# Token tiles split on GpSimd, gate products in one fp32r pass, gate and mask steps moved by one or two chunks

## The chip, the cores and the metric

One Trainium2 chip, all 8 cores, one launch; the cores don't talk to each other. The metric is the time of the slowest core in microseconds, the median over runs.

## What is computed

One inference layer of a hybrid decoder, d_model 2048, on 512 prompt tokens and 8 sequences with 4 new tokens each. In short:

```
proj = rmsnorm(x) @ w_in            # q, k, v, r, a_lr (16 columns), cb, cc, ch, cu, cv
loga = log_sigmoid(a_lr @ w_a2 + b_a) / 16
o    = gated linear attention(q, k, v, loga)    # S_t = diag(a_t) S_(t-1) + k_t v_t, o_t = q_t S_t
o_gla  = rmsnorm(o) * gla_g * silu(r)
o_conv = cb * conv3(cc * ch)
o_cm   = gelu(cu) * (causal 128x128 mixing of layernorm(gelu(cv)))
h = x + concat(o_gla, o_conv, o_cm) @ w_out
y = rmsnorm(h + swiglu(rmsnorm(h)))             # hidden width 5632
```

Outputs are y for both kinds of tokens and the new states of attention, convolution and chunk mixing. All data is fp32. The a_lr and w_a2 line is what the gate products compute.

## The kernel before, in words

Each core owns 64 prompt tokens and one 4-token sequence, 68 rows, and holds the whole x for what the attention state needs of earlier tokens. To keep fp32 accuracy with TensorE's faster fp32r format every matrix is split in a high part (the value cast to fp32r) and a low part (value minus high part), and a product is three passes: high by high, low by high, high by low (`three`, L432 to L434 when profiled).

All weights stream through the core as **chunks** of 128 x 1024 floats (512 KB; two k tiles by 512 columns), 384 of them, in the order of BLOCKS (L60): k (chunks 0 to 7), cv (8 to 15), q (16 to 23), cc (24 to 31), ch (32 to 39), cb, cu, v0, v1, r0, r1, the output projection, the gate and up matrices and the down matrix. For each chunk SP issues the DMA into a raw buffer, ScalarE casts it to w_hi (L1076), VectorE subtracts to w_lo (L1510), and TensorE multiplies. The order is written out by hand on each engine:

- TensorE runs the chunks in order; the dictionary `before` (L605) lists tasks that stand ahead of a chunk.
- ScalarE and VectorE run cast or low part of chunk c and then the tasks that `at(c, ...)` put there (L1009 to L1060 and L1437 to L1500).
- w_hi and w_lo are rings of RING = 4: the cast of chunk c waits until TensorE has used chunk c - 4 (L1075).
- SP loads as far ahead as raw buffers allow: 5 at first, 2 and 2 more in the q and cc blocks, 8 more (`room`) as `a_times_x` is done with the token tiles that lie in the same memory, and 8 (`late`) in v1 and r0. A buffer is free when VectorE has made the low part of its chunk. `raw_slots` (L79) plans this from AX_FIRST.
- GpSimd issues the small loads, builds the decay masks ufac and mfac and zeroes atk (L365 to L426); after its glag load (L412) it has only DMAs to issue.

The parts around the change:

**Gates.** TensorE's `low_rank` (ahead of chunk 8) makes a_lr transposed in banks 6 and 7, 32 rows: high and low weights stacked. ScalarE's `gates_out` (L741, at chunk 11) copies both halves to `alr` and frees the banks. `low_rank_gate(i)` (L488) multiplies 128 tokens of alr by wa2, both fp32, into bank 6 or 7 in turn; products 0 and 1 stand ahead of chunk 9, 2 and 3 ahead of chunk 12, 4 (the four new tokens) ahead of chunk 14. VectorE's `gate_pre(i)` (L1187) adds the bias into `loga` and frees the bank, at chunks 12, 12, 14, 14, 16. ScalarE's `log_sigmoid_exp` (Abs, Exp) stands at 13, 15, 16 and `log_sigmoid_ln` at 16, 17, 17. VectorE's `gate_log` stands at chunk 17 three times, then loga_hi and loga_lo split the result, and TensorE's `short_decays` (L499, ahead of chunk 20) and `decays` use it.

**Statistics.** At chunk 11 ScalarE squares the token tiles, and `own_std` and `token_std` take square roots (with a load of the Sqrt table) that VectorE's `tok_rstd` and `own_rstd` invert.

**A times x.** TensorE's `attention` (ahead of chunk 32) makes the scores at0 and at1; VectorE's `attention` (L1270) masks and scales them into atk at chunk 35, `atk_hi` and `atk_lo` split it at 36. `a_times_x(k)` (L550), k = 0 to 15, stands ahead of chunk AX_FIRST + k = 37 + k and multiplies token tile k by atk in 12 steps; it needs x_tok's tile k split in xt_h (a ring of XT = 4, `x_tile_hi`, L810, on ScalarE) and xt_l (`x_tile_lo`, L1139, on VectorE). These two are put at chunks 32, 33, 34, 37 and then AX_FIRST + k. `cm_masks` (L1157) applies a mask to the chunk-mixing weights at chunk 13; they are first used in block v0.

## Time and profile before

| | us |
|---|---|
| median of 3 runs | 711.01 (710.85 to 711.72) |
| profiled execution | 716.33 |
| its span, slowest core (core 5) | 714.5 |
| spans of the 8 cores | 707.4 to 714.5 |
| busy: PE 666.9, DVE 553.9, ACT 500.5, POOL 31.9 | of 714.5 |
| DMA: 214.69 MB, mean 300 GB/s | |

PE is TensorE, PEld its weight loads, DVE VectorE, ACT ScalarE, POOL GpSimd, SP the engine that issues the weight DMAs. Times count from the start of the span. The busy time of PE is modelled at its ends and says little about how well it is used; the steps from one start to the next say more. TensorE's granted clock is 1.00 (2.4 GHz) in every stretch that is discussed here.

### The profile page before, as it was taken

The numbers are of one execution on the slowest core, as the hardware profiler recorded it, in microseconds if no ns is written. First come the engines' busy times: TensorE is split into PE (matmuls) and PEld (weight loads), VectorE is DVE, ScalarE is ACT, GpSimd is POOL, SyncE is SP. The second block draws the span as 40 slices with busy tenths as digits, with TensorE's granted clock in tenths as the row PEclk, the third lists the DMA queues.
The fourth block names the chain that finished last, engine by engine and source line by source line (L and its number), as shares of the span: only waits on it lengthen the run. The fifth ranks groups of instructions, "written<-read, shape, count | busy, mean of one in ns | idle before, by whom it ended". The sixth has DMA issues, their size and how long they took to land.

```text
span 714.5 us, 8981 instructions; the slowest of 8 cores (707.4 to 714.5 us)
## 1 busy us (share of the span) xinstructions
PE 666.9 (93%) x3290; PEld 427.0 (60%) x3290; DVE 553.9 (78%) x610; ACT 500.5 (70%) x615; POOL 31.9 (4%) x42
## 2 busy tenths in 40 slices
PE   3999979999999999999999999999999999898995
PEld 3998546688797455656656544555455554454553
DVE  4543677987798699989988877878787786877785
ACT  4567587877757878897777656766666666666574
POOL 0142700000000000000000000000000000000000
PEclk9999999999999999999999999999999999999999
DMA  8997459988899999999999999999999999999971
GB/s 239 308 309 221 134 161 282 306 272 277 264 280 281 335 322 319 332 338 332 344 333 335 337 333 335 337 340 340 333 334 337 339 338 339 339 339 333 341 261 41
DMA packets 39684, 214.69 MB, mean 300 GB/s; under 512 B 4899, under 2 KB 4916, under 8 KB 22218
## 3 DMA queue, kind: packets, MB, share of 16 engines
q1 hardware_dynamic: 37600, 206.11, 87.7%
q0 software_dynamic: 1888, 7.95, 4.0%
q8 instruction: 26, 0.43, 0.3%
q10 hardware_dynamic: 152, 0.06, 0.1%
q14 instruction: 18, 0.15, 0.1%
HBM read 212.93 MB, written 1.16 MB: 300 GB/s over the span
## 4 chain that ended last, share of the span: by engine, by line
PE 38%; DMA 38%; DVE 13%; ACT 7%; issue 3%; SPq 0%; ACTq 0%; DVEq 0%
DMA raw<-w_gu_in 21%; DMA raw<-w_down_in 15%; PE bank L432 12%; PE bank L433 11%; PE bank L434 11%; DVE w_lo L1510 10%; ACT w_hi L1076 4%; DMA raw<-w_in_in 1%; ACT L710 1%; PE bank L483 1%; ACT log_terms L710 1%; PE bank L484 1%; DVE early L1205 0%; PE bank L440 0%; PE bank L441 0%
## 5 line engine op out<-in xcount | busy, mean ns | idle before, releaser
L1510 DVE TENSOR_TENSOR w_lo<-raw,w_hi 128x1024 fp32r<-128x1024 f32 x119 | 143.7, 1229 | 54.8 <-ACT w_hi L1076 52.2
L1076 ACT CAST w_hi<-raw 128x1024 fp32r<-128x1024 f32 x119 | 121.4, 1047 | 56.7 <-DMA raw<-w_gu_in 14.7
L432 PE MATMUL bank<-w_hi,hn 128*68 128x512 f32 x352 | 140.9, 400 | 11.2 <-DVE w_lo L1510 10.1
L433 PE MATMUL bank<-w_hi,hn 128*68 128x512 f32 x352 | 138.4, 393 | 0.0
L434 PE MATMUL bank<-w_lo,hn 128*68 128x512 f32 x352 | 138.3, 393 | 0.0
L1510 DVE TENSOR_TENSOR w_lo<-raw_room,w_hi 128x1024 fp32r<-128x1024 f32 x94 | 111.9, 1221 | 31.0 <-ACT w_hi L1076 29.6
L1076 ACT CAST w_hi<-raw_room 128x1024 fp32r<-128x1024 f32 x94 | 95.6, 1049 | 36.6 <-DMA raw_room<-w_gu_in 13.4
L1510 DVE TENSOR_TENSOR w_lo<-raw_late,w_hi 128x1024 fp32r<-128x1024 f32 x81 | 96.8, 1222 | 24.0 <-ACT w_hi L1076 21.8
L1076 ACT CAST w_hi<-raw_late 128x1024 fp32r<-128x1024 f32 x81 | 83.0, 1048 | 37.8 <-DMA raw_late<-w_gu_in 16.9
L432 PEld LDWEIGHTS bank<-w_hi,hn 128*68 128x68 f32 x352 | 48.5, 138 | 61.5 <-DVE w_lo L1510 25.0
L432 PE MATMUL bank<-w_hi,hid_h 128*68 128x512 f32 x176 | 70.7, 401 | 8.7 <-DVE w_lo L1510 8.5
L434 PE MATMUL bank<-w_lo,hid_h 128*68 128x512 f32 x176 | 69.2, 393 | 0.0
L433 PE MATMUL bank<-w_hi,hid_l 128*68 128x512 f32 x176 | 69.2, 393 | 0.0
L434 PEld LDWEIGHTS bank<-w_lo,hn 128*68 128x68 f32 x352 | 48.5, 138 | 32.6
L433 PEld LDWEIGHTS bank<-w_hi,hn 128*68 128x68 f32 x352 | 48.6, 138 | 26.6
L1510 DVE TENSOR_TENSOR w_lo<-raw_partner,w_hi 128x1024 fp32r<-128x1024 f32 x46 | 54.9, 1222 | 12.4 <-ACT w_hi L1076 11.0
L1510 DVE TENSOR_TENSOR w_lo<-early,w_hi 128x1024 fp32r<-128x1024 f32 x44 | 52.6, 1222 | 11.8 <-ACT w_hi L1076 10.8
L1076 ACT CAST w_hi<-raw_partner 128x1024 fp32r<-128x1024 f32 x46 | 47.0, 1048 | 19.8 <-PE bank L434 8.4
L1076 ACT CAST w_hi<-early 128x1024 fp32r<-128x1024 f32 x44 | 44.8, 1047 | 20.0 <-PE bank L434 7.5
L432 PE MATMUL bank<-w_hi,own 128*70 128x512 f32 x128 | 51.4, 401 | 6.6 <-DVE w_lo L1510 6.6
L434 PE MATMUL bank<-w_lo,own 128*70 128x512 f32 x128 | 50.3, 393 | 0.0
L433 PE MATMUL bank<-w_hi,own 128*70 128x512 f32 x128 | 50.2, 393 | 0.0
(239 smaller groups left out, 977.4 us busy)
## 6 DMA issues: line engine op xcount, KB each, us to landing
raw<-w_in_in SPq DMA_DIRECT2D x50, 512.0 KB, 7.9
raw_late<-w_gu_in SPq DMA_DIRECT2D x23, 1024.0 KB, 21.1
raw_room<-w_gu_in SPq DMA_DIRECT2D x23, 1024.0 KB, 21.4
raw<-w_gu_in SPq DMA_DIRECT2D x22, 1024.0 KB, 21.7
raw_room<-w_down_in SPq DMA_DIRECT2D x11, 1024.0 KB, 21.6
raw_late<-w_down_in SPq DMA_DIRECT2D x11, 1024.0 KB, 21.7
early<-w_gu_in SPq DMA_DIRECT2D x10, 1024.0 KB, 21.2
raw_partner<-w_gu_in SPq DMA_DIRECT2D x10, 1024.0 KB, 21.1
```

Of the source, the lines that this page charges most:

```text
L432: pe.matmul(out, op_h, mv_h, start=first, stop=False)
L433: pe.matmul(out, op_l, mv_h, start=False, stop=False)
L434: return pe.matmul(out, op_h, mv_l, start=False, stop=last)
L483: pe.matmul(banks[6 + a][0:2 * RANK, 0:HALF], both, x_hi[:, k, cols], start=k == 0, stop=False)
L484: last = pe.matmul(banks[6 + a][0:2 * RANK, 0:HALF], both, x_lo[:, k, cols], start=False, stop=k == KT - 1)
L710: return nc.scalar.activation(out, x, func, **kw)
L1076: nc.scalar.copy(w_hi[:, c % RING, :, :].rearrange("p k f -> p (k f)"), w[:, 0:CK * W])\
L1510: v.tensor_tensor(w_lo[:, c % RING, :, :].rearrange("p k f -> p (k f)"), w[:, 0:CK * W], f32(w_hi[:, c % RING, :, :].rearrange("p k f -> p ...
```

## The change

GpSimd takes over both halves of the tile split. The gate weights are stacked six times (96 rows): wa_hl holds the cast in rows 0 to 63 and the low part in rows 64 to 95; alr holds high, low, high, so that one fp32r pass sums high by high, low by high and high by low. The fifth product writes 68 rows. Products 2 and 3 move from ahead of chunk 12 to ahead of chunk 10, product 4 from 14 to 12; gate_pre from 14, 14, 16 to 13, 13, 15; the first gate_log from 17 to 16; cm_masks from 13 to 32; attention on VectorE from 35 to 34, atk_hi and atk_lo from 36 to 35; a_times_x and everything timed by AX_FIRST one chunk forward. gates_out stands ahead of the square roots at chunk 11. Where wa2 lay in ccb it now lies in its own view of the same memory, and wa_hl over gvp.

```diff
 X_PARTS = ((6, 10), (10, 14), (14, KT), (0, 6))
-AX_FIRST = FIRST["ch"] + 5
+AX_FIRST = FIRST["ch"] + 4
...
         wal_h, wal_l = wal_hl[:, :, 0, :], wal_hl[:, :, 1, :]
-        alr = sb("alr", [2 * RANK, TA])
+        alr = sb("alr", [6 * RANK, TA], F32R)
         prod = sb("prod", [P, 4, TW])
...
         gcv = sb("gcv", [TO, 512])
+        wa_hl = over(0, "wa_hl", [6 * RANK, 512])
         gvp = sb("gvp", [TW, 512])
...
         lnb = sb("lnb_s", [TO, 512])
+        wa2 = over(0, "wa2", [6 * RANK, 512], F32)
         ccb = sb("ccb", [TO, 512])
...
         y_out = E[0:TW, E_LOGA:E_LOGA + D]
-        b_a, wa2 = ex[:, 1, :], ccb[0:2 * RANK]
+        b_a = ex[:, 1, :]
         glag = ex[:].rearrange("p i f -> p (i f)")[0:TW]
...
                 g.dma_start(x_tok[:, k0:k1], t["x_tiles"][:, k0:k1]).then_inc(load[f"xtok{i}"], 16)
-            g.dma_start(wa2, t["w_a2"]).then_inc(load["wa2"], 16)
+            g.dma_start(wa2[:], t["w_a2"]).then_inc(load["wa2"], 16)
             g.dma_start(b_a, t["b_a"].partition_broadcast(P)).then_inc(load["ba"], 16)
...
             g.dma_start(glag, t["gla_g"].partition_broadcast(TW)).then_inc(load["glag"], 16)
+            for i in range(NT):
+                g.wait_ge(load[f"xtok{i}"], 16)
+            g.wait_ge(s["ms_done"], ms_n(f"e{HEADS - 1}"))
+            g.wait_ge(s["ss_tok"], 2 * NT + 2)
+            for k in range(KT):
+                tile = AX_TILES[k]
+                if k >= XT:
+                    g.wait_ge(s["ms_done"], ms_n(f"ax{k - XT}"))
+                g.tensor_copy(xt_h[:, k % XT], x_tok[:, tile]).then_inc(s["xt_hi"], 1)
+                g.wait_ge(s["xt_hi"], k + 1)
+                g.tensor_tensor(xt_l[:, tile], x_tok[:, tile], f32(xt_h[:, k % XT]), ALU.subtract).then_inc(s["xt_lo"], 1)
             g.wait_ge(s["ms_done"], ms_n(f"ax{KT - 1}"))
...
                 if i == 0:
-                    pe.wait_ge(s["alr_out"], 1)
-                    pe.wait_ge(load["wa2"], 16)
+                    pe.wait_ge(s["alr_out"], 2)
+                    pe.wait_ge(s["wa_lo"], 1)
                 if i < NT:
                     bank = take_ms(f"loga{i}")
-                    pe.matmul(bank[:, :], alr[:, i * P:(i + 1) * P], wa2, start=True, stop=True).then_inc(s["ms_done"], 1)
+                    pe.matmul(bank[:, :], alr[:, i * P:(i + 1) * P], wa_hl[:], start=True, stop=True).then_inc(s["ms_done"], 1)
                 else:
                     bank = take_ms("logas")
-                    pe.matmul(bank[C:TW, :], alr[:, TP:TA], wa2, start=True, stop=True).then_inc(s["ms_done"], 1)
+                    pe.matmul(bank[0:TW, :], alr[:, TP - C:TA], wa_hl[:], start=True, stop=True).then_inc(s["ms_done"], 1)
...
                 FIRST["cv"] + 1: [lambda: low_rank_gate(0), lambda: low_rank_gate(1)],
-                FIRST["cv"] + 4: [lambda: low_rank_gate(2), lambda: low_rank_gate(3)],
-                FIRST["cv"] + 6: [lambda: low_rank_gate(4)],
+                FIRST["cv"] + 2: [lambda: low_rank_gate(2), lambda: low_rank_gate(3)],
+                FIRST["cv"] + 4: [lambda: low_rank_gate(4)],
                 FIRST["q"] + 4: [short_decays],
...
                 for a in range(2):
-                    nc.scalar.copy(alr[:, a * HALF:(a + 1) * HALF], banks[6 + a][0:2 * RANK, 0:HALF]).then_inc(s["alr_done"], 1)
-                    act.wait_ge(s["alr_done"], a + 1)
-                    act.nop().then_inc(ms_free[a], 1)
-                act.nop().then_inc(s["alr_out"], 1)
+                    for r in (0, 4 * RANK):
+                        nc.scalar.copy(alr[r:r + 2 * RANK, a * HALF:(a + 1) * HALF], banks[6 + a][0:2 * RANK, 0:HALF])\
+                            .then_inc(s["alr_done"], 1)
+            def gate_weights_hi():
+                act.wait_ge(load["wa2"], 16)
+                nc.scalar.copy(wa_hl[:], wa2[:]).then_inc(s["wa_hi"], 1)
...
                 nc.scalar.copy(atk_h[:, 2 * j:2 * j + 2, :], atk[:, 2 * j:2 * j + 2, :]).then_inc(s["atk_hi"], 1)
-            def x_tile_hi(k):
-                part = [i for i, (k0, k1) in enumerate(X_PARTS) if k0 <= AX_TILES[k] < k1][0]
-                act.wait_ge(load[f"xtok{part}"], 16)
-                if k == 0:
-                    act.wait_ge(s["ms_done"], ms_n(f"e{HEADS - 1}"))
-                if k >= XT:
-                    act.wait_ge(s["ms_done"], ms_n(f"ax{k - XT}"))
-                nc.scalar.copy(xt_h[:, k % XT], x_tok[:, AX_TILES[k]]).then_inc(s["xt_hi"], 1)
...
             at(9, own_squares)
+            at(11, gate_weights_hi)
+            at(11, gates_out)
             at(11, own_std)
             at(11, token_std, 4, slice(0, 4))
-            at(11, gates_out)
             at(FIRST["cv"] + 5, log_sigmoid_exp, 0)
...
             at(FIRST["v0"], ln_std)
-            for k in range(KT):
-                at((FIRST["ch"], FIRST["ch"] + 1, FIRST["ch"] + 2, FIRST["ch"] + 5)[k] if k < XT else AX_FIRST + k, x_tile_hi, k)
-            at(FIRST["ch"] + 4, atk_hi, 0)
-            at(FIRST["ch"] + 4, atk_hi, 1)
+            at(FIRST["ch"] + 3, atk_hi, 0)
+            at(FIRST["ch"] + 3, atk_hi, 1)
             for k in range(KT):
...
-            def x_tile_lo(k):
-                dve.wait_ge(s["xt_hi"], k + 1)
-                tile = AX_TILES[k]
-                v.tensor_tensor(xt_l[:, tile], x_tok[:, tile], f32(xt_h[:, k % XT]), ALU.subtract).then_inc(s["xt_lo"], 1)
             def partner_sum():
...
                     v.tensor_copy(kT[:, h, a * HALF:(a + 1) * HALF], banks[2 * h + a][:, 0:HALF]).then_inc(free, 1)
+            def gate_weights_lo():
+                dve.wait_ge(s["wa_hi"], 1)
+                rows = slice(4 * RANK, 6 * RANK)
+                v.tensor_tensor(wa_hl[rows], wa2[rows], f32(wa_hl[rows]), ALU.subtract).then_inc(s["wa_lo"], 1)
+            def gates_lo():
+                for a in range(2):
+                    cols = slice(a * HALF, (a + 1) * HALF)
+                    dve.wait_ge(s["alr_done"], 2 * a + 2)
+                    v.tensor_tensor(alr[2 * RANK:4 * RANK, cols], banks[6 + a][0:2 * RANK, 0:HALF],
+                                    f32(alr[0:2 * RANK, cols]), ALU.subtract).then_inc(s["alr_out"], 1)
+                    dve.wait_ge(s["alr_out"], a + 1)
+                    dve.nop().then_inc(ms_free[a], 1)
...
             at(10, k_out)
+            at(11, gate_weights_lo)
             at(11, tok_sum)
+            at(11, gates_lo)
             at(11, tok_rstd, 1, slice(0, 4))
             at(11, own_rstd)
-            for i, c in enumerate((4, 4, 6, 6, 8)):
+            for i, c in enumerate((4, 4, 5, 5, 7)):
                 at(FIRST["cv"] + c, gate_pre, i)
-            at(FIRST["cv"] + 5, cm_masks)
-            at(FIRST["q"] + 1, gate_log, 0)
+            at(FIRST["ch"], cm_masks)
+            at(FIRST["q"], gate_log, 0)
             at(FIRST["q"] + 1, gate_log, 1)
...
             at(FIRST["cu"] + 7, norm_stats)
-            for k in range(KT):
-                at((FIRST["ch"], FIRST["ch"] + 1, FIRST["ch"] + 2, FIRST["ch"] + 5)[k] if k < XT else AX_FIRST + k, x_tile_lo, k)
-            at(FIRST["ch"] + 3, attention, 0)
-            at(FIRST["ch"] + 3, attention, 1)
-            at(FIRST["ch"] + 4, atk_lo, 0)
-            at(FIRST["ch"] + 4, atk_lo, 1)
+            at(FIRST["ch"] + 2, attention, 0)
+            at(FIRST["ch"] + 2, attention, 1)
+            at(FIRST["ch"] + 3, atk_lo, 0)
+            at(FIRST["ch"] + 3, atk_lo, 1)
             at(FIRST["v0"] + 2, sampled_attention)
...
             "vecs": vecs, "wal": cols["alr"].reshape(KT, P, RANK).transpose(1, 0, 2).reshape(P, -1),
-            "w_a2": np.concatenate([a["w_a2"][0][:, dk]] * 2), "b_a": a["b_a"][0][dk],
+            "w_a2": np.concatenate([a["w_a2"][0][:, dk]] * 6), "b_a": a["b_a"][0][dk],
             "tab": tab,
...
```

## Rows read from the trace of the kernel before

**Rows 1.** Windows of core 5: window, its length, busy of each engine, clock, DMA share, GB/s

```profile
60.00:100.00 40.00, 35.93 (x172) 22.08 (x171) 22.84 (x29) 30.30 (x40) 17.13 (x12) 1.00 0.46 128
...
140.00:220.00 80.00, 80.00 (x524) 68.27 (x523) 66.26 (x110) 57.54 (x89) 2.40 (x5) 1.00 0.86 265
...
400.00:680.00 280.00, 261.29 (x1094) 142.06 (x1092) 218.89 (x197) 183.91 (x196) 0.00 (x0) 1.00 1.00 337
```

**Rows 2.** The chain that ended last: start, length, what

```profile
390.03 21.86 DMA raw<-w_gu_in
```

**Rows 3.** Timeline of PE: start, length, what, [idle before, releaser]

```profile
69.86 1.98 PE L494 MATMUL bank<-ccb,alr 32*128 32x512 f32 x4
...
93.92 0.45 PE L432 MATMUL bank<-w_hi,own 128*70 128x512 f32 x1 [1.19 <-DVE w_lo L1510]
...
98.16 0.45 PE L432 MATMUL bank<-w_hi,own 128*70 128x512 f32 x1 [2.63 <-DVE w_lo L1510]
...
100.43 0.45 PE L432 MATMUL bank<-w_hi,own 128*70 128x512 f32 x1 [0.68 <-DVE w_lo L1510]
...
101.66 0.40 PE L434 MATMUL bank<-w_lo,own 128*70 128x512 f32 x1
101.89 0.39 PE L507 MATMUL bank<-u_fac,loga_h 128*64 128x512 f32 x1
```

**Rows 4.** Timeline of ACT, 66 to 93 us

```profile
66.15 1.28 ACT L710 ACT_TABLE_LOAD   x1
...
67.67 0.84 ACT L744 COPY alr<-bank 32x258 f32<-32x258 f32 x2
...
74.38 1.05 ACT L1076 CAST w_hi<-raw 128x1024 fp32r<-128x1024 f32 x1 [3.30 <-PE bank L441]
...
88.02 0.63 ACT L710 ACTIVATE log_terms<-early 4x512 f32<-4x512 f32 x1 [2.23 <-DVEq L1199]
...
91.58 1.03 ACT L1076 CAST w_hi<-raw 128x1024 fp32r<-128x1024 f32 x1
```

**Rows 5.** Groups by line and shape: busy us, mean ns | idle before

```profile
L1142 DVE TENSOR_TENSOR xt_l<-x_rows,xt_h 128x512 fp32r<-128x512 f32 x16 | 10.9, 684 | 0.0
...
L818 ACT CAST xt_h<-x_rows 128x512 fp32r<-128x512 f32 x16 | 9.9, 616 | 0.0
```

**Rows 6.** Timeline of DVE, 71 to 78 us

```profile
71.11 1.23 DVE L1510 TENSOR_TENSOR w_lo<-raw,w_hi 128x1024 fp32r<-128x1024 f32 x1 [1.31 <-ACT w_hi L1076]
72.25 1.64 DVE L1195 SCALAR_TENSOR_TENSOR early<-bank,small,ex 128x512 f32<-128x512 f32 x2
75.46 1.94 DVE L1510 TENSOR_TENSOR w_lo<-raw,w_hi 128x1024 fp32r<-128x1024 f32 x1 [1.56 <-ACT w_hi L1076]
77.32 1.23 DVE L1160 COPY_PREDICATED cm_w<-cm_m,cm_raw 68x272 f32<-68x272 int32 x2
```

**Rows 7.** Timeline of PE around the first products A times x

```profile
137.78 0.45 PE L432 MATMUL bank<-w_hi,own 128*70 128x512 f32 x1 [0.70 <-DVE w_lo L1510]
...
142.49 0.31 PE L432 MATMUL bank<-atk_h,xt_h 128*128 128x320 f32 x1
...
144.24 0.40 PE L432 MATMUL bank<-w_hi,own 128*70 128x512 f32 x1
...
145.62 0.31 PE L432 MATMUL bank<-atk_h,xt_h 128*128 128x320 f32 x1
```

**Rows 8.** Timeline of POOL

```profile
70.48 3.28 POOL L403 TENSOR_SCALAR u_fac<-cols_at,tab 128x512 fp32r<-128x512 f32 x2
...
75.27 1.04 POOL L399 TENSOR_TENSOR cols_at<-tab 128x512 f32<-128x512 f32 x1
76.41 2.68 POOL L403 TENSOR_SCALAR m_fac<-cols_at,tab 128x512 fp32r<-128x512 f32 x1
...
83.99 0.23 POOL L406 CAST m_fac<-tab 64x64 fp32r<-64x64 f32 x1
...
121.82 0.61 POOL L412 DMA_DIRECT2D ex<-gla_g_in  x1 [36.59 <-DVE kT L1258]
```

More of the change, by code:

```diff
@@ L131 @@
 E_SIZE = E_LOGA + 5 * 512
-EVENTS = """wal_hi wal_lo own_hi own_lo alr_out alr_done sum2 std_own rstd_own ss_tok std_tok rstd_tok q_tok gelu_cv ln_var
+EVENTS = """wal_hi wal_lo wa_hi wa_lo own_hi own_lo alr_out alr_done sum2 std_own rstd_own ss_tok std_tok rstd_tok q_tok gelu_cv ln_var
  ln_std vv_done z_pre z_abs z_exp z_ln loga_done ex_f kw_t ex_b exn_b kd_arg ex_kd kts_done ex_e exn_e k_scaled
```

## The prediction

> **What bounds the kernel now.** I read the windows first. From 400 to 680 us the DMA engines are busy all the time at 337 GB/s, and the chain of waits confirms it: every pair of chunks ends in a 21.86 us weight transfer [rows 1, 2]. From 60 to 100 us they are busy only 46%, from 140 to 220 us 86%: there SP has no free weight buffer, because one is freed only when VectorE has taken the low part of a chunk. So the DMA idles about 40 x 0.54 = 22 us and 80 x 0.14 = 11 us. The bytes don't change, so the end moves by whatever the consumption of chunks around 220 us moves, and an engine made faster after that point gains nothing. Between 140 and 220 us TensorE is busy for the whole window; a lead won before 140 us is therefore carried on unchanged.
>
> The lead must come from 66 to 140 us. There the TensorE rows show two things. The gate products run as full fp32: four instructions (two products) take from 69.86 to about 71.8, 0.95 us a product, five products in all [rows 3]. And TensorE waits for VectorE's low parts at chunks 17, 18 and 19 (1.19, 2.63 and 0.68 us) before short_decays can start at 101.89 [rows 3]. Those waits come from the serial gate work on ScalarE: it waits 3.30 us for TensorE before the cast of chunk 13, then 2.23 us for the fifth gate tile, then loads a table, and so casts chunk 17 only at 91.58 [rows 4].
>
> **The change part by part.** Chunk 8 is the first of block cv, 16 the first of q. A cv chunk is ten TensorE steps of 0.23 us (101.66 to 101.89), 2.3 us [rows 3].
>
> *Gate products.* fp32r in one pass should cost one 512-column step, 0.23 us, for 0.95: 5 x 0.72 = 3.6 us less on TensorE [rows 3]. In exchange ScalarE casts the 96x512 weights (about 0.62, as a 128x512 cast [rows 5]) and makes four copies for two. Two with a wait between took 0.84 us [rows 4]; four without, 1.2 us, so alr is out at about 68.9 (low_rank ends at the same 67.5). The 1.28 us Sqrt table load, now hidden in the wait for low_rank [rows 4], comes behind the copies: the stds are ready at 70.4 and the cast of chunk 12 starts at 70.5 for 70.03. VectorE adds one 0.68 us subtraction [rows 5] under low_rank and two of about 0.4 us, done at 69.8, when TensorE reaches the first product. Its rstd work then ends at 71.7, w_lo(12) at 73.0 (71.11 plus 1.23 before [rows 6]).
>
> *Gates two chunks earlier.* Products 2 and 3 now stand before chunk 10, but the two banks are freed by gate_pre(0) and gate_pre(1), which stay behind w_lo(12); the pair takes 1.64 us [rows 6]. TensorE: products 0 and 1 until 70.4, chunk 9 until 72.75, then banks at 73.8 and 74.65, chunk 10 from 74.95. That is a **new wait of 1.7 us** in place of none; behind it queue chunk 10 and the ScalarE casts that wait for its end. Fully hidden it would cost nothing, fully lost 1.7: I take it as lost for TensorE. Onward: chunk 11 ends at 79.6, chunks 12 to 15 at 82.15, 84.5, 86.8, 89.1.
>
> ScalarE: cast 13 at 72.75 (74.38 before [rows 4]); Abs, table, Exp until 78.05; cast 14; cast 15 at 79.65 (end of chunk 11); Abs and Exp without a wait, since tiles 2 and 3 are finished one chunk sooner; cast 16 from 82.7; the fifth tile is ready at 82.4, so the 2.23 us wait [rows 4] goes; Abs, Exp, table 1.28, Ln until 87.2; **cast 17 at 87.2 for 91.58**, 4.4 us earlier. The next Ln passes end at 89.85, cast 18 at 90.8. VectorE: gate_log(0) now goes ahead of w_lo(17), in the time in which it waits for that cast; w_lo(17) ends at 89.6, gate_log 1 and 2 at 91.4, w_lo(18) at 92.6, loga_lo, w_lo(19) at 94.9, loga_lo at 96.0. TensorE waits 0.7 and 0.95 us for chunks 18 and 19 instead of 1.19, 2.63 and 0.68, and **short_decays starts at 96.4 for 101.89: 5.5 us**. Check: 3.6 less products, 4.5 less old waits, minus 1.7 and 1.65 of new ones, is 4.8, and the rest is the issue gaps around each fp32 product. VectorE's own lead there is 5.4, and I carry 5.2. The mask copies (two, 1.23 us [rows 6]) leave this stretch.
>
> *Into A times x.* Here VectorE sets the pace: TensorE waits 0.70 us at 137.78 [rows 7]. Taken off VectorE: three subtractions of 0.68; off ScalarE: three casts of 0.62 [rows 5]. Put on VectorE at chunk 32: the masks, 1.23. Attention and atk move one chunk forward and so stand ahead of w_lo(35) and w_lo(36). On the old clock I get chunk 35 late by 0.5 us, the first A times x late by 0.25, and that product plus chunk 36 finished at 140.9 for 141.1: **0.2 us** gained. From there one product with one chunk takes 3.13 us (142.49 to 145.62 [rows 7]), all TensorE, before and after: the other twelve casts and subtractions go from engines with slack and bring nothing.
>
> *The tiles on GpSimd.* Each needs a 128x512 cast and a 128x512 subtraction. The second is priced by the 1.04 us tensor_tensor [rows 8]. No row shows the cast: at the least twice the 0.23 of the 64x64 one, 0.5; at the most the 1.56 of the tensor_scalar (two from 70.48 in 3.28) [rows 8]. I take 0.8, nearer to the other cast, so with two handshakes 2.0 us a tile, up to 2.8. The first four can start when the old glag DMA goes out (121.82 [rows 8], 5 us sooner now) and are ready some 7 us ahead of the first product. Tile 4 can start when the first product has run its 1.75 us (142.49 to 144.24 [rows 7]), and tile 15 is the twelfth from there, so it is late only if p, the time per tile, exceeds (15 x 3.13 - 1.75) / 12 = 3.77 us. The wait on "ax(k-4)" frees the ring; nothing but the s0 load of POOL's queue stands behind it, and that waited for ax(15) before.
>
> *The shared port.* The low part that began 0.19 us behind a GpSimd tensor_tensor took 1.94 instead of 1.23 us, ending 1.09 us behind it; the next GpSimd instruction took 2.68 instead of 1.56, as it waited for VectorE [rows 6, 8]. But w_lo at 71.11, begun inside a GpSimd tensor_scalar, took 1.23, its usual time [rows 6, 8]: not every GpSimd instruction blocks. In the products' stage VectorE has room. Between 127 and 131.5 (old clock) it has none: there two tiles overlap it, each able to block once, 0 to 1.04 us each. I take 0.4 apiece, **-0.8 us**. The Trainium skill (SBUF — State Buffer, section "SBUF: two separate sides") says the shared pair is an exclusive lock that is held for the whole instruction; by that both instructions of a tile block, and the term would be up to 2 us. The tensor_scalar row contradicts the whole-instruction part, the tensor_tensor row agrees.
>
> *At nothing.* The larger gate weights add 0.13 MB around 45 us; they land under the k block. Freeing room buffers one chunk earlier feeds an idle DMA (86%) and doesn't change how many buffers there are at 220 us.
>
> **Sum.** 5.2 + 0.2 - 0.8 = **4.6 us**. The profiled execution took 716.33 (span 714.5), 5.3 more than the median of the runs, 711.01; it would come to 711.7, and the median, by the same difference, to **706.4 us**.
>
> **Rivals.**
> A. *The new bank wait is covered and VectorE has no port trouble.* Then casts 15 to 17 come 1.5 us earlier and the 0.8 stays: 4.6 + 1.5 + 0.8 = 6.9, 704.1. For it: ScalarE, not TensorE, holds casts 14 and 17. Against: cast 15 needs the end of chunk 11. 0.17.
> B. *The lead is half eaten at the port.* Each of the first four tiles holds VectorE up by 0.8 us while it leads TensorE into chunk 35, 3.2 us in place of 0.8: 4.6 - 2.4 = 2.2, 708.8. For it: all of VectorE's work there but the reads of PSUM has two inputs in SBUF. Against: the first two tiles fall in a stretch where ScalarE holds the pace. 0.15.
> C. *Nothing comes through*, within 0.2% of before: the gain is in time in which the DMA would have had to be ahead. Against: the 33 us of idle DMA ahead of 220 us [rows 1]. 0.06.
> D. *Slower: GpSimd becomes the bound of A times x.* The place is the wait on xt_lo, the price 12p - 45.4 us. It needs p above 3.77, and the whole gain of 4.6 is gone from p = 4.2. With the dear cast, 1.56 + 1.04 + 0.2, and both blocked by a low part (1.13 us, as the 2.68 row [rows 8]), p = 5.06: 15.3 lost, net 10.7 slower, 721.7; at p = 4.5, 715.0. Against: a low part covers 1.23 of each 3.13 us, so two blocks per tile are rare. The Trainium skill (GPSIMD Engine Reference, section Engine selection) advises VectorE for such work, GpSimd being about two times slower with two inputs; 1.04 against 0.68 us here is 1.5. 0.07.
>
> **How the numbers follow.** 0.55 for the forecast, whose own range is 704.8 to 707.8 (port 0 to 2 us, bank wait half hidden). Adding A and B needs 703.2 to 709.2; this leaves out C and D and a little at each end, under 2 in 10. A measurement tells about 0.2%, 1.4 us, from no change. Faster by more: forecast, A and B, 0.87; within: 0.06; slower: 0.07.
>
> **What the profile would show.** Right: L494 in five instructions near 0.39 us long, 0.23 apart; a TensorE wait of 1 to 2 us ahead of chunk 10; cast 17 at 86.5 to 88; no ScalarE wait above 1 us for gate terms; short_decays near 96.4; A times x at a pace of 3.1 us with no wait for GpSimd; DMA idle between 60 and 100 us shorter by 4 to 5 us, all later windows alike; low parts of 1.5 to 2.2 us where GpSimd runs. Wrong: TensorE waiting for POOL, a pace over 3.3 us, or a lead at 100 us that is no longer there at 220.

## The result, and the profile after

The changed kernel is slower: 712.39 us against 710.73 (medians of 20 runs each), ratio 1.0023, 95% interval 1.0014 to 1.0032. The prediction was 706.4, faster. The profiled execution took 711.38 with a span of 709.5 on its slowest core, core 3. As the chips differ a little, every comparison below is a ratio to the kernel before on the same chip. In some executions cores of one die run at a lower granted clock and some per cent longer; the ratios leave these out, and in three profiles (four_back_at_11, ax_late_at_11, masks_at_53_again) two cores ran so and the other six are the undisturbed ones.

A lead of a few microseconds is hard to see in the span, since the long weight-bound end varies by up to 3 us from core to core. So I compare three milestones, each counted from the start of GpSimd's first `cols_at` subtraction, which starts when low_rank has ended: **D**, the first matmul of short_decays; **A**, the first A times x matmul; **S**, GpSimd's issue of the DMA `gla_p_out`. A comes one chunk (about 1.4 us of TensorE) earlier by definition where AX_FIRST is one smaller; S is the fair one. On core 3 of the changed kernel S is 220.53 - 65.86 = 154.67, from the two outer rows here (GpSimd's timeline):

```profile
65.86 1.03 POOL L401 TENSOR_TENSOR cols_at<-tab 128x512 f32<-128x512 f32 x1 [16.81 <-PE bank L498]
...
118.42 1.67 POOL L424 CAST xt_h<-x_rows 128x512 fp32r<-128x512 f32 x1
120.18 1.31 POOL L426 TENSOR_TENSOR xt_l<-x_rows,xt_h 128x512 fp32r<-128x512 f32 x1
121.45 1.60 POOL L424 CAST xt_h<-x_rows 128x512 fp32r<-128x512 f32 x1
123.13 1.30 POOL L426 TENSOR_TENSOR xt_l<-x_rows,xt_h 128x512 fp32r<-128x512 f32 x1
...
220.53 0.59 POOL L435 DMA_DIRECT2D gla_p_out<-early  x1 [21.56 <-DVE early L1327]
```

| milestone, us from `cols_at` | before | after |
|---|---|---|
| D | 34.1 to 35.3 | 29.8 on five cores; 31.4, 31.4 and 31.9 on three |
| A | 71.5 to 71.9 | 69.2 to 72.1 |
| S | 151.9 (one core 152.4) | 151.2 on two cores, 152.5 to 152.6 on three, 154.1, 154.2 and 154.7 on three |

At D the best cores are 4.3 us ahead, near the forecast. At S the best are ahead by 0.7, most are behind, and three by 2.3 to 2.8. The metric is that of the slowest core. The spread at D before has a cause of the same kind: between 90 and 110 us the granted clock is 0.91 on cores 1, 2, 4 and 6 of the kernel before, the four with D above 34.5, and 1.00 on the others; at A all of them but core 4 have made it up. (The 1.00 "in every stretch" named ahead of the prediction holds for core 5, on which it was read.) Two places spend the lead.

**First place: TensorE at chunk 10.** TensorE's timeline, core 3:

```profile
72.62 0.49 PE L508 MATMUL bank<-wa_hl,alr 96*128 96x512 f32 x1 [1.83 <-DVEq L1213]
73.93 0.50 PE L508 MATMUL bank<-wa_hl,alr 96*128 96x512 f32 x1 [0.81 <-DVEq L1213]
...
76.10 0.63 PE L446 MATMUL bank<-w_hi,own 128*70 128x512 f32 x1
76.53 0.63 PE L447 MATMUL bank<-w_hi,own 128*70 128x512 f32 x1
...
78.16 0.39 PE L446 MATMUL bank<-w_hi,own 128*70 128x512 f32 x1
78.39 0.40 PE L447 MATMUL bank<-w_hi,own 128*70 128x512 f32 x1
...
97.71 0.39 PE L521 MATMUL bank<-u_fac,loga_h 128*64 128x512 f32 x1
```

Products 2 and 3 stand waiting for their banks, 1.83 and 0.81 us, 2.64 in all; on the seven other cores 1.3 and 0.8. From 75 to 78 us the steps are 0.43 us apart and not 0.23: the clock has gone from 2.4 to 1.2 GHz. The windows of 74 to 80 us, core 3 and then core 1, give the granted clock (after the busy times):

```profile
74.00:80.00 6.00, 6.00 (x20) 3.71 (x21) 3.23 (x4) 4.45 (x4) 5.90 (x5) 0.72 0.37 124
```

```profile
74.00:80.00 6.00, 6.00 (x28) 3.83 (x27) 3.68 (x5) 5.18 (x6) 5.90 (x5) 1.00 0.29 94
```

TensorE is "busy" for all of the window both times, but did 20 matmuls on core 3 and 28 on core 1. The clock is 0.72 on exactly the three cores (0, 3, 7) whose D is later than on the others. Cores 0 and 7 have the same waits as the five and are 1.55 us later: that is the clock alone. Core 3 adds 0.5 us of wait, and that comes from VectorE: the low part ahead of gate_pre took 0.5 us longer there. VectorE's rows of core 3 and of core 1:

```profile
70.13 1.73 DVE L1526 TENSOR_TENSOR w_lo<-raw,w_hi 128x1024 fp32r<-128x1024 f32 x1
```

```profile
70.08 1.23 DVE L1526 TENSOR_TENSOR w_lo<-raw,w_hi 128x1024 fp32r<-128x1024 f32 x1
```

GpSimd began a tensor_scalar of the decay masks (u_fac, 1.55 us where nothing is in the way) at 70.09 on core 3 and at 70.05 on core 1. On core 3 it kept its 1.55 us and the low part was stretched; on core 1 it took 2.60 us and the low part kept its 1.23. So a tensor_scalar of GpSimd can hold VectorE up too, though here for 0.5 us and not for its whole length.

**Second place: the entry of A times x.** VectorE's timeline, core 3, where GpSimd splits its first four tiles:

```profile
119.54 0.58 DVE L1267 TENSOR_TENSOR bS<-kT,bS 128x16 f32<-128x16 f32 x1
...
120.97 1.60 DVE L1526 TENSOR_TENSOR w_lo<-raw_partner,w_hi 128x1024 fp32r<-128x1024 f32 x1 [0.64 <-ACT w_hi L1081]
...
123.27 2.25 DVE L1526 TENSOR_TENSOR w_lo<-raw,w_hi 128x1024 fp32r<-128x1024 f32 x1
125.44 2.29 DVE L1160 COPY_PREDICATED cm_w<-cm_m,cm_raw 68x272 f32<-68x272 int32 x2
127.88 3.61 DVE L1526 TENSOR_TENSOR w_lo<-early,w_hi 128x1024 fp32r<-128x1024 f32 x2
```

A low part takes 1.23 us, two 2.35, the masks 0.96 and bS 0.17 where nothing is in the way (mask_only, below). Here they take 1.60, 2.25, 3.61, 2.29 and 0.58, together 4.4 us more; 3.6 of it falls behind 123.27, where VectorE has no idle time between its instructions that could take it up. The low part from 123.27 begins 0.14 us behind the start of a GpSimd subtraction (123.13 to 124.43) and ends at 125.52, near 124.43 + 1.23: it stood until that was over. A cast does it too: bS, 0.17 us long, ends at 120.12, as the cast from 118.42 ends at 120.09. TensorE pays next:

```profile
131.54 0.45 PE L446 MATMUL bank<-w_hi,own 128*70 128x512 f32 x1 [0.61 <-DVE w_lo L1526]
...
135.64 0.45 PE L446 MATMUL bank<-w_hi,own 128*70 128x512 f32 x1 [2.49 <-DVE w_lo L1526]
135.92 0.49 PE L447 MATMUL bank<-w_hi,own 128*70 128x512 f32 x1
136.21 0.63 PE L448 MATMUL bank<-w_lo,own 128*70 128x512 f32 x1
```

The wait ahead of the first A times x is 2.49 us for 0.70 before [rows 7], and behind it the steps grow to 0.43 us once more. In the window 132 to 142 us the clock is 0.83 on six cores, 1.00 on cores 1 and 4, which have the smallest S.

Further on all is as before: A times x runs at 3.14 us a chunk, and the DMA still idles ahead of 220 us (core 3, 140 to 220 us: 0.91 at 266 GB/s, for 0.89 and 273 on core 3 before; 400 to 680: 1.00 at 339, for 336).

### The profile page after: what moved, and what is told of

It is laid out like the page before. It is cut to its first block, busy times and chain, and to the rows that moved or that the text cites. A ratio compares the mean times of both kernels' runs of the same rounds, so it can differ in the third digit from the quotient of the medians.

```text
span 709.4 us, 8966 instructions; the slowest of 8 cores (701.8 to 709.5 us)
## 1 busy us (share of the span) xinstructions
PE 664.2 (94%) x3285; PEld 428.6 (60%) x3285; DVE 550.4 (78%) x597; ACT 494.7 (70%) x602; POOL 73.0 (10%) x74
## 4 chain that ended last, share of the span: by engine, by line
PE 42%; DMA 35%; DVE 12%; ACT 7%; issue 3%; SPq 0%; ACTq 0%; DVEq 0%
DMA raw<-w_down_in 18%; DMA raw<-w_gu_in 15%; PE bank L446 13%; PE bank L447 13%; PE bank L448 13%; DVE w_lo L1526 8%; ACT w_hi L1081 4%; DMA raw<-w_in_in 2%; ACT L724 1%; PE bank L497 1%; PE bank L498 1%; ACT log_terms L724 0%; DVE early L1221 0%; PE bank L454 0%; PE bank L455 0%
## 5 line engine op out<-in xcount | busy, mean ns | idle before, releaser
L1526 DVE TENSOR_TENSOR w_lo<-raw_room,w_hi 128x1024 fp32r<-128x1024 f32 x95 | 113.4, 1222 | 17.7 <-ACT w_hi L1081 14.1
L1081 ACT CAST w_hi<-raw_room 128x1024 fp32r<-128x1024 f32 x95 | 97.5, 1049 | 40.4 <-PE bank L448 16.9
L1526 DVE TENSOR_TENSOR w_lo<-raw_partner,w_hi 128x1024 fp32r<-128x1024 f32 x45 | 54.7, 1236 | 19.4 <-ACT w_hi L1081 19.2
L448 PE MATMUL bank<-w_lo,hid_h 128*68 128x512 f32 x176 | 69.2, 393 | 0.0
## 6 DMA issues: line engine op xcount, KB each, us to landing
raw_late<-w_gu_in SPq DMA_DIRECT2D x23, 1024.0 KB, 20.4
```

The source lines that it names most:

```text
L448: return pe.matmul(out, op_h, mv_l, start=False, stop=last)
L1081: nc.scalar.copy(w_hi[:, c % RING, :, :].rearrange("p k f -> p (k f)"), w[:, 0:CK * W])\
L1526: v.tensor_tensor(w_lo[:, c % RING, :, :].rearrange("p k f -> p (k f)"), w[:, 0:CK * W], f32(w_hi[:, c % RING, :, :].rearrange("p k f -> p ...
```

## The experiments

**Batch 1: the parts alone.** *tiles_only*: the kernel before, with the splits moved to GpSimd.

> The kernel before with one part of the change: GpSimd splits all 16 token tiles, everything else stays. Port theory: from the glag load on (54.0 us behind the end of low_rank) VectorE's low parts run beside GpSimd and take up to 2.2 us instead of 1.22, as in the changed kernel; three subtractions of 0.6 us go, some 3.7 us of holding up comes, so the first A times x starts 1 to 2 us later than 71.5 and the kernel is 1 to 2 us slower (712 to 713). Rival (the order of masks and attention costs the time, not the port): the first A times x comes at 71.5 or earlier and the kernel is equal or up to 1 us faster.

Measured 1.0038 (1.0024 to 1.0052); A 73.1 for 71.5, S 153.5 for 151.9 (one core 73.5 and 153.9): 1.6 us lost, with no other part of the change. GpSimd's first tiles, core 5:

```profile
121.36 0.64 POOL L421 CAST xt_h<-x_rows 128x512 fp32r<-128x512 f32 x1
122.09 2.15 POOL L423 TENSOR_TENSOR xt_l<-x_rows,xt_h 128x512 fp32r<-128x512 f32 x1
124.19 0.60 POOL L421 CAST xt_h<-x_rows 128x512 fp32r<-128x512 f32 x1
124.88 2.26 POOL L423 TENSOR_TENSOR xt_l<-x_rows,xt_h 128x512 fp32r<-128x512 f32 x1
```

Unhindered, the cast is 0.60 us and the subtraction 1.30; each grows when it meets a VectorE instruction, as VectorE's do when they meet it.

*gates_only*: the kernel before, with the fp32r gate products over 96 rows (and the casts and subtractions that they need) at the old chunks.

> The kernel before with the gate products in fp32r on 96 rows, all steps at their old places. If the products are worth the 3.6 us that I summed, TensorE reaches each later chunk earlier by up to 3.6 us and short_decays starts at about 31 us behind the end of low_rank instead of 34.1 to 35.3; kernel 2.5 to 3.5 us faster (707.5 to 708.5). If ScalarE's waits for the gate tiles hold the chain instead, TensorE's gain turns into longer waits for low parts and less than 1.5 us comes through. No TensorE wait at the products, so the granted clock should stay 1.00 between 66 and 80 us on every core.

Measured 1.0014 (0.9996 to 1.0032), an interval that includes no change; D 34.7 to 36.1, S 152.6 to 152.7 (one core 153.4): nothing gained, and by S 0.7 us lost. ScalarE's timeline (core 3), then the window of 90 to 110 us and TensorE's waits in it (core 0):

```profile
86.92 0.63 ACT L713 ACTIVATE log_terms<-early 4x512 f32<-4x512 f32 x1 [2.23 <-DVEq L1221]
```

```profile
90.00:110.00 20.00, 14.75 (x58) 9.14 (x59) 15.66 (x17) 16.38 (x22) 0.00 (x0) 0.74 0.62 181
```

```profile
93.84 0.70 PE L435 MATMUL bank<-w_hi,own 128*70 128x512 f32 x1 [5.14 <-DVE w_lo L1534]
...
98.08 0.70 PE L435 MATMUL bank<-w_hi,own 128*70 128x512 f32 x1 [1.41 <-DVE w_lo L1534]
```

The old 2.23 us wait for the fifth gate tile [rows 4] is there to the hundredth. TensorE gives up its products much sooner (a pair 0.50 us, for 1.91 before), and that time has become waits for low parts (5.14 us in one, for 1.19 and 2.63 in two [rows 3]). Behind them comes a clock of 0.74 on cores 0, 1 and 7 and of 0.91 on the others. In this order TensorE does not set the pace of the stage.

*no_gpsimd*: the changed kernel with all splits on ScalarE and VectorE.

```diff
...
-                g.tensor_copy(xt_h[:, k % XT], x_tok[:, tile]).then_inc(s["xt_hi"], 1)
...
+            for k in range(KT):
+                at((FIRST["ch"], FIRST["ch"] + 1, FIRST["ch"] + 2, FIRST["ch"] + 4)[k] if k < XT else AX_FIRST + k, x_tile_hi, k)
...
+            for k in range(KT):
+                at((FIRST["ch"], FIRST["ch"] + 1, FIRST["ch"] + 2, FIRST["ch"] + 4)[k] if k < XT else AX_FIRST + k, x_tile_lo, k)
...
```

> The changed kernel with the token tiles back on ScalarE and VectorE (chunks 32, 33, 34, 36 and on), all else as changed. Port theory: the low parts from 116 to 134 us return to 1.22 us, the TensorE waits of 0.6, 0.6 and 2.5 us ahead of the first A times x shrink to under 1.5 us together, the kernel is 1.5 to 3 us faster than the changed one (709.5 to 711). Rival (masks and attention moved in front of the low parts are the cause): three subtractions of 0.6 us come on top and it is 0 to 2 us slower than the changed one (712.5 to 714.5).

Measured 0.9983 (0.9971 to 0.9995): faster than before, and 0.4% below the changed kernel. S 149.6 to 151.2, but 153.9 on core 1, whose clock is 0.79 from 74 to 90 us.

*gates_late*: the changed kernel with products 2 to 4, gate_pre and gate_log at their old chunks.

> The changed kernel with products 2, 3 and 4, gate_pre and the first gate_log back at their old chunks. Wait-and-clock theory: the TensorE waits of 1.3 to 1.8 and 0.8 us ahead of products 2 and 3 are gone and the granted clock of 74 to 80 us is 1.00 on all cores (0.72 on three of the first four cores' records before), but the late tiles hold ScalarE again; short_decays starts near 31 us behind the end of low_rank on every core, where it was 29.8 on five cores and 31.4 to 31.9 on three. Since the slowest core counts, the kernel is equal to the changed one or up to 1 us faster. Rival (the shift is worth its 2 us whatever the clock): 1.5 us or more slower than the changed one.

Measured 1.0075 (1.0054 to 1.0096), S 155.6 to 157.8. The shift of the gate steps is worth over 3 us, even with its waits and its clock: S is 3.1 us later than in the changed kernel on the slowest core and 4.4 on the best. My expectation missed and the rival held.

**Batch 2: the two places.** *keep_busy*: dummy matmuls while TensorE waits.

```diff
+WARM = (6, 2)
...
+                if i in (2, 3):
+                    pe.wait_ge(acc("q")[1], acc("q")[2])
+                    pe.wait_ge(s["lo_ready"], XCH + FIRST["cv"] + 3)
+                    for n in range(WARM[i - 2]):
+                        pe.matmul(acc("q")[0][0:TO, :], own_h[:, n, :], w_hi[:, 2, 0, :], start=True, stop=True)
```

> The changed kernel with eight dummy matmuls (own_h by w_hi, written to the bank that the q accumulation uses later, six ahead of gate product 2 and two ahead of product 3), so that TensorE works while it waits for its banks. Theory W (the granted clock falls because TensorE stands still): the clock is 1.00 on all cores between 74 and 80 us, short_decays starts 29.8 us after the cols_at subtraction on all cores, where in the changed kernel it starts at 29.8 on five and at 31.4 to 31.9 on three, and the time is 0.5 to 1.5 us below the changed kernel's ratio of 1.0023 to before, so about 1.0010. Theory L (the clock falls for another reason, by core): the same clock of 0.72 on two or three cores, short_decays unchanged at up to 31.9, ratio 1.002 or, by the added matmuls, 1.003.

Measured 1.0009 (0.9997 to 1.0021). TensorE and the window of core 3:

```profile
71.39 1.57 PE L511 MATMUL bank<-w_hi,own 128*70 128x512 f32 x6
72.86 0.50 PE L514 MATMUL bank<-wa_hl,alr 96*128 96x512 f32 x1
73.20 0.63 PE L511 MATMUL bank<-w_hi,own 128*70 128x512 f32 x2
74.17 0.50 PE L514 MATMUL bank<-wa_hl,alr 96*128 96x512 f32 x1 [0.34 <-DVEq L1219]
```

```profile
74.00:80.00 6.00, 5.83 (x25) 3.77 (x26) 3.92 (x5) 4.92 (x5) 5.90 (x5) 1.00 0.38 149
```

The products start as late as before, since the banks are no earlier, but the clock is 1.00 on all eight cores. D is 29.8 on seven (30.3 on the eighth), S 151.2 to 152.7: the late group of cores is gone. Useless work on the waiting engine took 1 us off the medians' ratio; the two intervals just overlap, and the milestones are the clearer evidence. One profile of eight cores is little, but all profiles together say the same: with products 2 and 3 ahead of chunk 10 and no dummies (the changed kernel, no_gpsimd, four_back, masks_at_53 twice, masks_at_13) the clock fell between 74 and 80 us on 18 of 46 undisturbed cores; with them ahead of chunk 11, where they wait 0.6 us at most (the six such runs below), on none of 44; here on none of 8. So the fall comes with the wait, and only on some of the cores that wait. Why on these and not on the others is open. The Trainium skill (TensorE: Matmul & The Clock Gate, Part 1) says that the clock is set by how busy TensorE has been recently, and that one kernel runs more or fewer matmuls at the low clock from run to run; the spread over cores with one and the same wait agrees.

*gates_at_11*: `FIRST["cv"] + 2` becomes `FIRST["cv"] + 3` for products 2 and 3.

> The changed kernel with gate products 2 and 3 ahead of chunk 11 in place of 10, one chunk later, when their banks are already free. Theory W (waiting TensorE costs its wait of 2.6 us and the clock behind it): the TensorE wait at products 2 and 3 is under 0.3 us, the clock between 74 and 80 us is 1.00 on more cores, gate_pre at chunk 13 is still in time, short_decays starts 28.5 to 29.8 us after cols_at on all cores, and the ratio is 0.999 to 1.001. Rival (the shift is worth its time whatever the wait): short_decays at 30.5 or later, because product 3 and so its gate_pre come later, ratio 1.002 or above.

Measured 1.0008 (0.9998 to 1.0018). D is 28.9 on all cores but one (29.4), 0.9 below the best of the changed kernel, with a clock of 1.00 from 74 to 90 us. Yet S is 151.6 to 152.5, where cores 1 and 4 of the changed kernel, which had none of the clock's trouble, have 151.2: nothing of the 0.9 arrives. TensorE at the entry, core 4:

```profile
133.82 0.45 PE L446 MATMUL bank<-w_hi,own 128*70 128x512 f32 x1 [2.48 <-DVE w_lo L1526]
...
135.46 0.47 PE L446 MATMUL bank<-atk_h,xt_h 128*128 128x320 f32 x1
135.73 0.47 PE L447 MATMUL bank<-atk_h,xt_l 128*128 128x320 f32 x1
```

The wait is no longer than in the changed kernel (2.49), and A still comes 0.7 us sooner on this core than on core 4 of that one (68.5 for 69.2). The lead is lost behind it: the first product runs at 0.27 us a step for 0.15, and between 132 and 142 us the clock is 0.83 on all eight cores, where it was on six in the changed kernel and on two in keep_busy behind the same wait. Why on all eight here is open.

*four_back*: tiles 0 to 3 split on ScalarE and VectorE, GpSimd has 4 to 15.

> The changed kernel with token tiles 0 to 3 split on ScalarE and VectorE again (at chunks 32, 33, 34 and 36) and the other twelve on GpSimd. Port theory (what GpSimd costs is its collisions with VectorE at the entry of A times x, where VectorE leads TensorE): the low parts of chunks 32 to 37 take 1.2 us again instead of 1.5 to 2.3, the TensorE wait ahead of the first A times x step falls from 2.5 to about 1 us, the first A times x step is 1.5 to 2 us earlier, and the ratio is that of the kernel with no GpSimd tiles (0.9983) or 0.5 us better, as TensorE's pace hides GpSimd's other tiles. Rival (GpSimd costs over the whole stretch): first step as early as without GpSimd, but the last A times x later than there, ratio 1.001 or more.

Measured 0.9972 (0.9962 to 0.9983), 0.5% below the changed kernel. A 67.1 on four cores, up to 69.2 on those with a clock of about 0.72 at chunk 10; S 149.4 to 151.6.

*no_gpsimd_at_11*: no GpSimd splits, products 2 and 3 ahead of chunk 11, the mask at chunk 53.

> The changed kernel with all token tiles back on ScalarE and VectorE, products 2 and 3 ahead of chunk 11, and the mask of the chunk-mixing weights moved behind A times x (chunk 53). All three theories together: gates as in gates_at_11, the entry of A times x free of GpSimd and of the two mask instructions (2.5 us on VectorE, or 1.2 each). If they add: ratio 0.995 to 0.997, first A times x step 67.5 to 69 us after cols_at. If the clock's fall by core decides instead: 0.998 to 1.000, with single cores at a clock of 0.8 between 74 and 90 us setting the time.

Measured 0.9945 (0.9932 to 0.9958), at the good end of what was expected for parts that add. A is 65.6 to 65.8 and S 147.6 to 147.9 on **all** cores. VectorE and TensorE of core 0:

```profile
120.69 1.23 DVE L1534 TENSOR_TENSOR w_lo<-raw,w_hi 128x1024 fp32r<-128x1024 f32 x1 [0.27 <-ACT w_hi L1082]
121.83 0.68 DVE L1148 TENSOR_TENSOR xt_l<-x_rows,xt_h 128x512 fp32r<-128x512 f32 x1
122.43 1.22 DVE L1534 TENSOR_TENSOR w_lo<-early,w_hi 128x1024 fp32r<-128x1024 f32 x1
```

```profile
130.16 0.45 PE L435 MATMUL bank<-w_hi,own 128*70 128x512 f32 x1 [0.95 <-DVE w_lo L1534]
...
131.64 0.42 PE L435 MATMUL bank<-atk_h,xt_h 128*128 128x320 f32 x1
131.89 0.31 PE L436 MATMUL bank<-atk_h,xt_l 128*128 128x320 f32 x1
132.04 0.31 PE L437 MATMUL bank<-atk_l,xt_h 128*128 128x320 f32 x1
```

Four subtractions of 0.68 us put back on VectorE, 2.7 us, cost less than the 4.4 us by which four tiles elsewhere stretched it. The wait is 0.95 us, and the clock between 132 and 142 us is 1.00 on all eight cores.

**Batch 3: the mask.** *masks_at_53* (the changed kernel, `at(FIRST["ch"], cm_masks)` becomes `at(FIRST["cu"] + 5, cm_masks)`), *masks_at_13* (its old place), *four_back_at_11* (four_back, gates at 11, mask at 53) and *no_gpsimd_gates_11* (no_gpsimd_at_11 with the mask at 32).

> The changed kernel with only the mask of the chunk-mixing weights moved, from chunk 32 to chunk 53, behind A times x. Port theory (VectorE leads TensorE between chunks 32 and 36, and what is put there delays A times x): the two mask instructions took 2.3 us there, so the first A times x step is 2 us earlier against cols_at, and the ratio goes from 1.0023 to 0.999 to 1.000. Rival (the wait ahead of A times x is only the last of a slack that something else fills, such as the GpSimd tiles themselves): under 0.7 us earlier, ratio 1.0015 to 1.0025.

> The changed kernel with the mask back at chunk 13, where it was before. If the mask's place in the gate stage was what the change freed: VectorE hands over the gate sums 1.2 to 2.5 us later, short_decays 31 us or later after cols_at, but the entry of A times x is 2 us quicker, so the ratio is near the changed kernel's, 1.002 to 1.004. Rival (the mask at 13 was hidden behind ScalarE's gate chain, so moving it to chunk 32 was a loss and nothing else): short_decays at 29.8 as in the changed kernel, A times x 2 us earlier, ratio 0.999 to 1.000, the same as masks_at_53.

> no_gpsimd_at_11 with tiles 4 to 15 on GpSimd in place of ScalarE and VectorE (tiles 0 to 3 stay with them; gate products 2 and 3 ahead of chunk 11, mask at chunk 53). Theory (only the collisions at the entry cost; behind it TensorE sets the pace and GpSimd's tiles are hidden): the same time as no_gpsimd_at_11 within 0.1%, ratio 0.9940 to 0.9955, A times x at the same pace of 3.13 us a chunk. Rival (GpSimd's tiles cost in the steady stretch, where each low part of VectorE is stretched, or pay, as ScalarE and VectorE are relieved of 24 instructions): ratio above 0.997, or below 0.993.

> The changed kernel without GpSimd tiles and with gate products 2 and 3 ahead of chunk 11, but with the mask at chunk 32: the difference to no_gpsimd_at_11 (0.9945) is the mask alone, the difference to no_gpsimd (0.9983) the gates alone. From the traces: the mask is 2 instructions of 1.23 us, so the first A times x step at 67.9 us after cols_at in place of 65.7 and a ratio of 0.997 to 0.998; the gates then bring the rest, 0 to 1 us. Rival (the gates bring most of it, as the TensorE wait and the fall of the clock are gone): ratio 0.995 to 0.996.

masks_at_53 gave 1.0057 (1.0007 to 1.0106), and in the fourth batch, as *masks_at_53_again*, 1.0001 (0.9969 to 1.0034): too wide to price it by its time. Its S, 149.6 to 151.2, is 1.6 below the changed kernel's for the best core. masks_at_13 gave 0.9983 (0.9967 to 0.9999), with D 29.8 on seven cores and S 149.5 to 151.1, which is the rival's outcome: at 13 the mask had cost nothing, and its move to 32 was a loss by itself. four_back_at_11 gave 0.9939 (0.9922 to 0.9957), S 147.4 to 147.5 on the six cores that ran undisturbed in its profile: GpSimd's other twelve tiles are hidden. no_gpsimd_gates_11 gave 0.9986 (0.9950 to 1.0021), which tells nothing of its rival; S is 148.7 to 148.8 on five cores and 150.2 on three, for 147.6 to 147.9 with the mask elsewhere. The three are those whose clock is 0.83 to 0.86 between 132 and 142 us; the wait ahead of A times x is 2.0 us here, for 0.95.

**Batch 4: what was open.** *mask_only* is the kernel before with `at(FIRST["cv"] + 5, cm_masks)` as `at(FIRST["ch"], cm_masks)`; *four_back_mask_13* is four_back_at_11 with the mask at 13; *ax_late_at_11* is no_gpsimd_at_11 with attention, atk and A times x one chunk later, as before the change.

> The kernel before with one edit: the mask of the chunk-mixing weights at chunk 32 instead of 13. Theory M (VectorE leads TensorE from chunk 32 to 36, and what is put there delays A times x; at 13 the mask was hidden behind ScalarE): the first A times x step 1.5 to 2.5 us later against cols_at than before's 71.46, ratio 1.002 to 1.003. Rival (the mask costs only together with GpSimd's tiles, which stretch it): under 0.5 us later, ratio 0.9995 to 1.0008.

> The kernel of masks_at_53 once more, since its interval (1.0007 to 1.0106) told nothing while its profiled run had A times x 1.6 us earlier than the changed kernel. By the traces: 0.9985 to 0.9995. Rival: the mask is worth nothing, 1.0015 to 1.0025.

> four_back_at_11 with the mask at chunk 13 (before's place) instead of 53: GpSimd has tiles 4 to 15, gate products 2 and 3 ahead of chunk 11. Theory M: the mask is hidden at 13, ratio within 0.1% of four_back_at_11 (0.9939), first A times x step 65.1 us after cols_at. Rival (now that the gate stage is shorter, VectorE has no room at chunk 13): short_decays later than 28.9 by 0.5 to 1.2 us, ratio 0.995 to 0.996.

> no_gpsimd_at_11 with the attention steps and A times x one chunk later, as before the change (attention 35, atk 36, A times x from 37). If VectorE's early low parts at the entry are what A times x waits for and the shift by a chunk only relabels them: ratio 0.9945 to 0.9955, the last A times x at the same time as in no_gpsimd_at_11. Rival (the shift lets A times x free its memory a chunk earlier, or adds a wait by the attention operations in front of the low parts): a difference of over 0.15% either way.

mask_only: 1.0019 (1.0010 to 1.0029), A 72.6 for 71.5, S 153.0 for 151.9 (one core 154.5). One line moved costs 1.1 us, without GpSimd; I had expected 1.5 to 2.5. VectorE, core 3:

```profile
125.12 1.23 DVE L1510 TENSOR_TENSOR w_lo<-raw,w_hi 128x1024 fp32r<-128x1024 f32 x1 [0.26 <-ACT w_hi L1076]
126.26 0.96 DVE L1160 COPY_PREDICATED cm_w<-cm_m,cm_raw 68x272 f32<-68x272 int32 x2
127.37 0.69 DVE L1142 TENSOR_TENSOR xt_l<-x_rows,xt_h 128x512 fp32r<-128x512 f32 x1
127.98 1.22 DVE L1510 TENSOR_TENSOR w_lo<-early,w_hi 128x1024 fp32r<-128x1024 f32 x1
```

From 126 us on there is no idle time between VectorE's instructions, so the 0.96 us and the gap behind it go through whole. four_back_mask_13: 0.9931 (0.9916 to 0.9947), S 147.4 (one core 148.0): the old place is free in the faster kernel too. ax_late_at_11: 0.9928 (0.9915 to 0.9941), S 147.4 on five of the six undisturbed cores, 148.6 on the other, for 147.6 to 147.9 with the shift. By S the shift of A times x brings nothing and costs some 0.3 us; the two intervals overlap, so the times can't tell.

## Why the prediction was wrong

**The bound: right.** The lead at S does reach the end, in every kernel whose time is known well enough: -4.5 gives 0.9928, 0.9931 and 0.9939 (4.3 to 5.1 us), -4.1 gives 0.9945 (3.9), +1.6 gives 1.0038 (2.7), +1.1 gives 1.0019 (1.3). Rival C is out.

**The gates: the size was near, one term credited wrongly.** I had 5.5 us at D (28.6 after `cols_at`), and 5.2 carried. Measured at D: 4.3 in the best cores, 4.7 (29.4) in ax_late_at_11, where 4.5 of it arrive at S. But the sum opened with 3.6 us less on TensorE, and gates_only shows that faster products at their old chunks lose 0.7: nothing comes without the shift. (What the shift brings with the old products, no run shows.) Counted from `cols_at` (67.78 on core 5 of the kernel before), cast 17 was forecast at 19.4, for 23.8 before; it came at 22.5 on core 3 (88.35 - 65.86) and 20.4 on core 1.

**The bank wait: sized right, priced too low.** 1.7 us was forecast; it was 2.1 on seven cores and 2.64 on core 3. What the prediction had not at all is what comes behind: on three cores of eight TensorE, having stood, ran at 1.2 GHz for 3 to 4 us. The sum has no term for the clock. The 1.55 us that this costs fall on some cores only, and the slowest core is the time.

**VectorE's account at the entry of A times x: the step that failed.** "Here VectorE sets the pace" was right. The account then read: three subtractions off, +2.0; the masks on, -1.2; "**0.2 us** gained" in sum, which leaves some 0.6 for the shift of A times x; and "I take 0.4 apiece, **-0.8 us**" for the port.

- The masks and the shift were priced about right: 1.1 us (mask_only) and some 0.3 (ax_late_at_11).
- Moving the tiles to GpSimd was to bring +2.0 - 0.8 = +1.2 us. It costs: 1.6 us in the old order (tiles_only), the subtractions saved already counted. I counted two tiles at 0.4; all four meet VectorE, and stretch it by 4.4 us, 3.6 of it where it has no idle time.
- In the new order it costs more. no_gpsimd_gates_11 and gates_at_11 differ only in who splits the tiles, and the best core's S is 148.7 in the one and 151.6 in the other: 2.9 us. Part of that is the clock, 0.83 at the entry on all cores of gates_at_11: the three cores of no_gpsimd_gates_11 that lost it too stand at 150.2, so 1.4 us are left where both have lost it. At A, ahead of the slower steps, the best cores are 1.8 us apart (66.7 and 68.5).

Rival B had the mechanism, at 0.8 apiece, 3.2 us; it came out faster than before all the same, as it had kept the +2.0 and had nothing for the clock. My sentence on the locked pair (by the Trainium skill, SBUF — State Buffer, section "SBUF: two separate sides", it is held for the whole instruction) gave 2 us for two tiles. The low part from 123.27 agrees with it. The tensor_scalar that I held against it was too little to go by: on core 3 of the changed kernel such an instruction did hold a low part, for 0.5 us of its 1.55; the whole length that the page states does not come out for it.

**GpSimd's own time: right.** Forecast 2.0 us a tile, measured 0.6 + 1.3 and the handshakes unhindered, 2.9 with VectorE in the way; both are under 3.77 (tile 4 alone took 4.4, its cast 3.06), and TensorE never waits for GpSimd. Rival D is out, and with it the only way in which I had let the change lose.

Put together from the runs, each one edit from the next, by the best core's S: 4.5 us gained with the gates alone (ax_late_at_11), 0.3 lost with the shift of A times x, 1.1 with the mask at 32, 2.9 with the tiles on GpSimd; that makes +0.2, about nothing, and is where gates_at_11 stands. The products at chunk 10 in place of 11 then move S from 151.6 to 152.5 to 151.2 to 154.7, which puts the slowest core 2.2 us further back. A loss of 1.7 us was measured. How the clock's loss at chunk 10 and at the entry share out on one core stays open. What was left lying is the 0.7% of ax_late_at_11 and four_back_mask_13: the gate part of the change, with the products one chunk later than in it.

## What to carry to other kernels

Moving work off an engine helps only where that engine has no slack, and where VectorE has none, what GpSimd does must be counted against it: here a GpSimd subtraction of 1.30 us cost the low part that met it 1.0 us, and four tiles cost VectorE more than the subtractions saved. Give GpSimd the tiles that fall where TensorE sets the pace; twelve of them were free there (four_back_at_11). And a wait newly put on TensorE should be priced twice, once as idle time and once for the slower steps behind it on the worst of eight cores; one chunk later it was 0.6 us at most, and D came sooner still.

## What had not been expected of the hardware

- The same wait of 2.1 us left the clock at 1.00 on five cores and took it to 0.72 (between 74 and 80 us) on two, for 1.55 us. With eight dummy matmuls in the wait it was 1.00 on all.
- GpSimd's 128x512 cast to fp32r is 0.60 us alone, 1.60 when it meets a low part and up to 3.55 in one tile (the first that GpSimd has in four_back); its subtraction is 1.30, up to 2.26.
- Of a low part and a GpSimd tensor_scalar begun within 0.04 us of each other, on one core the low part took 0.5 us longer, on another the tensor_scalar 1.05.
- Two masked copies of 68x272 take 0.96 us alone (mask_only), 1.23 beside a GpSimd tensor_scalar [rows 6, 8] and 2.29 beside a cast and a subtraction.
- A TensorE that takes less time can bring nothing at all: a pair of products in 0.50 us for 1.91, and the wait of 2.23 us on ScalarE unchanged.
